# Down projections of the feed-forward blocks: the first 1024 columns of a piece issued in one of sixteen divisions

### What does this kernel compute?

```python
def swiglu(x, w_in, w_out):
    a, b = jnp.split(x @ w_in, 2, axis=-1)
    return (jax.nn.silu(a) * b) @ w_out        # w_out: 2816 x 1024

x = x + 0.5 * swiglu(rmsnorm(x, ffn1_norm[l]), w_ffn1_in[l], w_ffn1_out[l])
...
x = x + 0.5 * swiglu(rmsnorm(x, ffn2_norm[l]), w_ffn2_in[l], w_ffn2_out[l])
```

### Which lines change?

In the pieces of `down(4)` to `down(18)`, the first pass over the first row tile (1024 of the piece's 6144 matmul columns) takes its columns in a division picked by `j % 16`: two, three or four matmuls of 192 to 512 columns. None crosses a PSUM bank. All other matmuls of a piece stay at 256 columns, and the products, their order by column and the waits are the same.

```diff
+QUARTERS = tuple((c, c + 256) for c in range(0, 1024, 256))
+FIRST_ROW = [tuple((a, b) for a, b in zip((0,) + c, c + (1024,))) for c in (
+    (512, 768), (256, 512), (272, 512, 768), (240, 512, 768), (512,), (288, 512, 768), (224, 512, 768), (304, 512, 768),
+    (208, 512, 768), (248, 512, 768), (264, 512, 768), (256, 512, 784), (256, 512, 752), (272, 512, 784), (192, 512, 768), (320, 512, 768))]
...
                     for w, v, first, last in passes():
                         for t in range(TT):
-                            for n in range(4):
-                                mm(ys[2 * t + n // 2][:, n % 2 * S:(n % 2 + 1) * S], hT[v][:, j % HIDDEN, t * P:(t + 1) * P],
-                                   s[w][:, n * S:(n + 1) * S], first and j == 0 and n % 2 == 0, False)
+                            cuts = FIRST_ROW[j % 16] if j >= GROUP and first and t == 0 else QUARTERS
+                            for c0, c1 in cuts:
+                                n = c0 // 512
+                                mm(ys[2 * t + n][:, c0 - n * 512:c1 - n * 512], hT[v][:, j % HIDDEN, t * P:(t + 1) * P],
+                                   s[w][:, c0:c1], first and j == 0 and c0 % 512 == 0, False)
                     free()
```

### What did one profiled run look like?

One profiled execution on the slowest core, in us unless ns is written; L12 is line 12 of the kernel. 1 busy time (PEld: TensorE's weight loads), 2 busy tenths in 40 slices (PEclk: granted clock), 3 DMA queues, 4 the chain that ended last, 5 costly groups with the idle time before them and its releaser, 6 DMA issues.

```text
span 2598.7 us, 51896 instructions
## 1 busy us (share of the span) xinstructions
PE 2559.8 (99%) x21550; PEld 2425.2 (93%) x21550; DVE 874.5 (34%) x1518; ACT 1284.1 (49%) x1934; POOL 2032.9 (78%) x906
## 2 busy tenths in 40 slices
PE   8999999999999999999999999999999999999998
PEld 7999999899899989989989998998999999898998
DVE  2754364211232436421121133833122122474212
ACT  4545555444444455544444445754444444574443
POOL 7988666898898866689888876478888888547886
PEclk9999999999999999999999999999999999999999
DMA  6566543555656654655565556245556556535554
GB/s 235 189 203 203 187 138 131 195 192 190 209 189 200 203 186 139 163 195 194 188 199 193 187 185 221 91 165 194 193 181 206 194 179 196 194 99 179 195 193 139
DMA packets 128753, 475.04 MB, mean 183 GB/s; under 512 B 14432, under 2 KB 14432, under 8 KB 127520
## 3 DMA queue, kind: packets, MB, share of 16 engines
q1 hardware_dynamic: 124704, 454.09, 53.0%
q0 software_dynamic: 3840, 17.83, 2.4%
HBM read 469.24 MB, written 2.62 MB: 182 GB/s over the span
## 4 chain that ended last, share of the span: by engine, by line
PE 91%; DVE 5%; ACT 2%; DMA 1%; issue 1%; POOL 1%; DVEq 0%; SPq 0%; ACTq 0%; POOLq 0%
PE psA L381 50%; PE psY L381 38%; PE psT L432 2%; DMA ring<-in_weights 1%; ACT upper L1876 1%; DVE psY L1279 0%; POOL rest L1065 0%; ACT xT_upper L1876 0%; PE psT L654 0%; DVE psY L1267 0%; DMA cst<-in_consts 0%; DVE st L1364 0%; DVE x L1294 0%; ACT G L1907 0%; DVE Sc L1339 0%
## 5 line engine op out<-in xcount | busy, mean ns | idle before, releaser
L1065 POOL TENSOR_TENSOR rest<-ring,upper 128x1024 fp32r<-128x1024 f32 (+1 forms) x834 | 1993.2, 2411 | 503.8 <-ACT upper L1876 492.5
L1876 ACT ACTIVATE upper<-ring 128x1024 fp32r<-128x1024 f32 (+1 forms) x834 | 870.7, 1053 | 797.4 <-DMA ring<-in_weights 796.4
L381 PE MATMUL psA<-xT_upper,upper 128*128 128x256 f32 x2784 | 377.6, 278 | 0.6 <-ACT arena L1876 0.6
L381 PE MATMUL psA<-xT_upper,rest 128*128 128x256 f32 x2784 | 373.9, 277 | 0.0
L381 PE MATMUL psA<-xT_rest,upper 128*128 128x256 f32 x2784 | 373.6, 277 | 0.0
L1320 DVE TENSOR_TENSOR psA<-sil,psA 128x256 f32<-128x256 f32 x144 | 61.8, 429 | 921.9 <-ACT sil L1876 921.8
L381 PEld LDWEIGHTS psA<-xT_upper,upper 128*128 128x128 f32 x2784 | 346.5, 188 | 3.0 <-ACT arena L1876 1.3
L381 PEld LDWEIGHTS psA<-xT_upper,rest 128*128 128x128 f32 x2784 | 342.8, 188 | 0.0
L381 PEld LDWEIGHTS psA<-xT_rest,upper 128*128 128x128 f32 x2784 | 342.8, 188 | 0.0
L381 PE MATMUL psY<-upper,hT_upper 128*128 128x256 f32 (+1 forms) x1312 | 205.8, 289 | 0.7 <-DVE hT_rest L1322 0.6
L381 PE MATMUL psY<-upper,hT_rest 128*128 128x256 f32 (+1 forms) x1312 | 205.8, 289 | 0.0
(11 more groups left out here) (282 smaller groups left out, 2996.1 us busy)
## 6 DMA issues: line engine op xcount, KB each, us to landing
ring<-in_weights SPq DMA_DIRECT2D x862, 512.0 KB, 3.9
G<-in_rows POOLq DMA_DIRECT2D x6, 1024.0 KB, 6.9
G<-in_rows POOLq DMA_DIRECT2D x7, 512.0 KB, 6.1
arena<-rel_by_distance POOLq DMA_DIRECT2D x8, 256.0 KB, 7.7
x<-in_x SPq DMA_DIRECT2D x2, 512.0 KB, 5.6
par<-in_params POOLq DMA_DIRECT2D x4, 256.0 KB, 5.7
xn<-in_mem POOLq DMA_DIRECT2D x1, 1024.0 KB, 9.3
memory_transposed<-arena POOLq DMA_DIRECT2D x1, 1024.0 KB, 5.4
```

The costliest lines, as they stand in the source:

```text
L381: i = pe.matmul(out, lhsT, rhs, start=start, stop=stop)
L1065: pool.tensor_tensor(rest[:, r, 0:n], ring[:, r, 0:n], upper[:, r, 0:n], ALU.subtract)\
L1876: act.activation(out, in_, func, **kw).then_inc(*up)
```

### How fast was the old version?

| | |
|---|---|
| median of three runs | 2599.66 us |
| the profiled execution, its own time | 2600.61 us |
| span of the profiled execution | 2598.7 us |
| TensorE matmul (PE) busy | 2559.8 us, 99% of the span, 21550 matmuls |
| TensorE weight load (PEld) busy | 2425.2 us, 93% |
| GpSimd (POOL) busy | 2032.9 us, 78% |
| ScalarE (ACT) busy | 1284.1 us, 49% |
| VectorE (DVE) busy | 874.5 us, 34% |
| granted TensorE clock, mean | 0.999 |
| DMA | 475.04 MB, 183 GB/s |

### What did the forecast say?

TensorE, busy for 99% of the span, was taken to bound the kernel; dropping 32 matmuls saves 0.2 us and uneven splits cancel, giving 2599 us, between 2588 and 2603 us.

### Faster or slower?

Run time stayed within half a per cent, up by 0.46%.

The kernel after takes 2612.38 us (median of ten runs, 2608.62 to 2614.44), the kernel before in the same comparison 2599.52 us: the ratio is 1.0046, with a 95% interval of 1.0036 to 1.0056. The change made the kernel slower, by some 13 us.

A forecast was written before the change was run, and what follows sets the result against it.

The forecast's parts named there:

- TensorE bounds the kernel, and what the divisions cost per matmul goes straight into the time.: Whole kernel: TensorE busy for 99% of the span; only matmuls on the chain where the change acts.
- The uneven splits move columns from one matmul to its neighbour, which cancels: In unevenly divided pieces (272 and 240, 192 and 320): time goes by columns, so no net change.
- no wait, transfer or buffer is moved by more than one matmul: Around the divided pieces: claimed no shift in waits, transfers or buffers larger than one matmul.
- Joining two matmuls saves 5 ns.: 512 columns take 230 ns, 256 take 117.5; tiles 4, 16 and 17 drop 32 matmuls in all: 0.2 us.
- The slower end named, narrow matmuls held to 117.5 ns, 2601 us.: Divided passes: narrow matmuls no quicker than 117.5 ns, wide ones pay extra columns; 1.4 us in all, 2601 us.
- The faster end, all 24 matmuls brought to the up pace, 2588 us.: Touched down pieces: broken rhythm brings matmuls from 117.9 to 113.8 ns; 0.1 us a piece, 12 us; faster by over 0.3%: 0.18.

### Why was the prediction wrong?

The prediction was 2599 us and no change beyond 0.3%, between 2588 and 2603 us, and 0.07 for slower; measured were 2612.38 us against 2599.52 us, ratio 1.0046 (1.0036 to 1.0056).

**The main cause.** TensorE issues the 256-column matmuls of these pieces at one of two steady paces, quick (some 113 ns apart) or slow (some 118 ns), at the full granted clock. A division that makes a down piece end at the quick pace makes the up tile behind it run at the slow one. An up tile has 48 matmuls and a down piece 24, so each such turn wins less than 0.1 us and loses 0.2 us. In one block, the second, the downs gained 0.78 us and the untouched ups lost 2.34 us; over all eight blocks the ups lost 18.2 us and the downs gained 6.7 us, a net of 11.5 us of the 13.2 us between the profiled spans. One division (288, 224, 256, 256) at the start of all 120 pieces, which leaves their end quick, cost 0.55%; with a second division in the last four matmuls, which leaves the end uneven and slow, the kernel took 0.998 of the time before (0.9968 to 0.9993), and the ups behind the divided pieces were all quick. Why there are two paces, and why an up takes the other one, stays open.

**"TensorE bounds the kernel, and what the divisions cost per matmul goes straight into the time."** Right: matmul busy time rose by 12.6 us, and the time by 12.9 us.

**"The uneven splits move columns from one matmul to its neighbour, which cancels"; "no wait, transfer or buffer is moved by more than one matmul."** This is the step that failed. It took the time of a matmul as a function of its own width, and looked for side effects only among waits, transfers and buffers. So it put the change in the untouched up tiles at nothing; in the second block they lost 2.34 us. What crossed from the divided matmuls to others was the pace: the divided first pass turned it for the rest of its piece, and the end of the piece decided it for the 48 matmuls of the next up, with no idle time of TensorE between them.

**Joining two matmuls saves 5 ns.** Right in kind: with all 120 pieces in two matmuls of 512 columns, which in seven of the eight blocks left the downs slow and the ups quick, the second block took 146.31 us instead of 146.51 us, and the ratio of 1.0005 (0.9994 to 1.0015) cannot tell that from zero. In the third block the pace turned all the same, and it took 1.60 us more than before.

**The slower end named, narrow matmuls held to 117.5 ns, 2601 us.** Not what happened. Within an uneven pair the distances are not those of the widths (129 ns behind the 288 columns and 104 ns behind the 224, then 124 before the quick pace is reached), but the whole piece came out shorter than an even one: 114.0 against 117.6 ns a matmul.

**The faster end, all 24 matmuls brought to the up pace, 2588 us.** Its first half came true in part: in 89 of the 120 pieces, as a rule 11 of the 15 in a block, the greater part of the 24 matmuls ran at the quick pace, and the downs gave back 6.7 us instead of 12 us. It left out that the ups' own quick pace was bound to the slow downs. The rows had both paces side by side, 5.46 us for 48 and 2.83 us for 24, and the prediction saw that width did not explain them; it then gave the open question a chance on one side only.

The Trainium skill, in "TensorE: Matmul & The Clock Gate", section "Back-to-back issue gap", gives the distance of isolated matmuls on a warm clock, and not of a stream of weight loads and matmuls as here, as their columns divided by 2.4 GHz plus some 2.5 ns. For 256 columns that makes an estimate of 109 ns. No pace here agrees: 113, 118 and, with the activations moved, 118.3 ns. That formula has one number per width, where this kernel has several at the same width.

### What carries over to other kernels?

Where TensorE has no gaps left, look at the distance between the starts of equal matmuls, stretch by stretch: two values for one width mean that a pace is at stake, and a change that touches a few matmuls can turn it for many that it does not touch. Judge such a change by the pace of the stretch behind it, and weigh both stretches by their matmuls. The places of the tensors in SBUF belong to the same question: with the activations and what is allocated behind them 32 bytes further on, the kernel before took 2633.97 us in its one run instead of 2602.23 us, 1.2% more, and no division cost as much.

### What did the runs show of the hardware?

- Equal matmuls of 256 float32r columns, each with its own weight load, ran at 113.3 or at 117.7 ns, steady over 24 to 48 matmuls, with a granted clock of 1.00 and no idle time in either. A quick up behind a slow down needed three or four matmuls to settle (121, 122, 116, 114 and then 113 ns in one of the kernel before).
- Between a piece with the weights moving and the next one with the weights stationary the pace turned: the up behind a slow down was quick and the up behind a quick down slow in 119 of 120 cases before, as many after, and as many with the division 288, 224, 256, 256 in all pieces. A few uneven widths were enough to choose the pace, but it also turned without them: in the fourth block after the change the first four pieces, with even quarters, ran at 113.3 ns, and the up behind them at 117.9 ns.
- With the activations and the tensors allocated behind them 32 bytes further on, and nothing else different, the ups ran at 118.3 ns and never at the quick pace, and the downs at 113 ns (one run). The Trainium skill, in "TensorE: Matmul & The Clock Gate", section "Step-by-step: what each phase is for", says that loading the next tile's weights does not take read bandwidth from the running matmul, since the two operands have read ports of their own. The runs do not say what the matmuls waited for, but a time that depends on the operands' places does not follow from that sentence.
